# The remaining query pieces of a product-key expert layer, computed inside the making of the gate matrix

### What does this kernel compute?

```python
def _peer(x, w_q, sub_keys, u, v):
    def one(xb):                                   # 128 tokens at a time
        qh = (xb @ w_q).reshape(PEER_TOKENS, PEER_HEADS, 2, PEER_HALF)       # 8 heads, 2 x 128
        s = jnp.einsum('thpd,hpnd->thpn', qh, sub_keys).astype(jnp.float32)  # 128 sub-keys each
        s1, i1 = lax.top_k(s[:, :, 0], PEER_TOPK)  # 16
        s2, i2 = lax.top_k(s[:, :, 1], PEER_TOPK)
        cand = (s1[..., :, None] + s2[..., None, :]).reshape(...)
        sc, ci = lax.top_k(cand, PEER_TOPK)
        e = (index of the expert from i1, i2, ci)  # one of 16384
        gate = jax.nn.softmax(sc, axis=-1)
        ue, ve = u[e], v[e]
        act = jax.nn.gelu(jnp.einsum('thkd,td->thk', ue, xb), approximate=False)
        return jnp.einsum('thk,thkd->td', (gate * act).astype(ve.dtype), ve)
```

### What was edited?

The last pass is cut into units of half the size: 16 units of one column block of the query weights for two tiles each in the first layer, 8 units of two blocks for one tile in the second. All of them are now computed inside the making of G: every 6th step of the first layer and every 8th of the second, TensorE computes one unit's queries right behind the step's product, ScalarE moves them behind `move_G` of the same step, and the key scores and their move follow two and three steps later. None is ahead of G any more. The loads of the query weights are spread over the same steps. During the stream VectorE searches one small unit a block for 16 (8) blocks, where it was one large unit every other block. `EXP_GATHERED` is None, so `gate_exp(nd)` of the first gathered tile stands where it stood, behind the last `move_s`. The order on VectorE (all one-hots, then the search and the routing of the first gathered tile) and that on GpSimd are unchanged.

```diff
--- before.py
+++ after.py
@@ -1401,10 +1401,10 @@
         self.ng, self.nd = len(self.GT), len(self.DT)
         self.SEQ = self.DT + [self.GT[0]] + self.GT[:0:-1]
         self.passes = [[p] for p in range(self.nd + 1)] + [list(range(self.nd + 1, self.nt))]
-        self.units = [(p, m, 4 // len(self.passes[p])) for p in range(self.nd + 2)
-                      for m in range(0, 2 * PH, 4 // len(self.passes[p]))]
+        self.size = [4] * (self.nd + 1) + [2 // len(self.passes[-1])]
+        self.units = [(p, m, self.size[p]) for p in range(self.nd + 2) for m in range(0, 2 * PH, self.size[p])]
         self.first = [[u[0] for u in self.units].index(p) for p in range(self.nd + 2)] + [len(self.units)]
-        self.ahead = 2 if layer == 0 else 0
+        self.every = 32 * self.nd // (len(self.units) - self.first[self.nd + 1])
         self.homes = [t for t in self.DT + self.GT] + ([4, 5] if layer == 1 else [])
         self.total = self.ng * PICKS
         self.early = 0
@@ -1446,10 +1446,13 @@
     KIND1 = NTX
     REST = first[nd + 1]
     SEARCH2 = NU - REST
-    CAND2 = [0, 2 * SEARCH2, 44]
+    CAND2 = [0, SEARCH2, 44]
     EXP_BLOCK = [0, CAND2[1] + 7, CAND2[2] + 7]
     CHUNKS = 16 * (nd + 2)
-    CHUNKS_AHEAD = min(CHUNKS, plan.chunks_done(REST + plan.ahead - 1) + 3)
+    CHUNKS_AHEAD = 16 * (nd + 1) + 3
+    EVERY = plan.every
+    EXP_GATHERED = None
+    PER_UNIT = plan.size[-1]
 
     upto = plan.upto
 
@@ -1463,7 +1466,7 @@
         gelus = core.ring[:, 14336:14336 + 4 * nd * P].rearrange("p (a n) -> p a n", a=4)
         skT = work[:, 0:2048].rearrange("p (m n) -> p m n", n=KEYS)
         qT = work[:, 2048:3072].rearrange("p (a n) -> p a n", a=2)
-        sc2 = work[:, 3072:7168].rearrange("p (n x) -> p n x", x=512)
+        sc2 = work[:, 3072:7168].rearrange("p (n x) -> p n x", x=256)
         rows = work[:, 7168:9216].rearrange("p (a d) -> p a d", a=2)
         hotA = work[:, 7168:8704].rearrange("p (a t n) -> p a t n", a=HOTS, t=4)
         hotB = work[:, 8704:10240].rearrange("p (a t n) -> p a t n", a=HOTS, t=4)
@@ -1596,10 +1599,14 @@
                 load_u(j)
             for j in range(4):
                 load_v(j)
+            sent = CHUNKS_AHEAD
             for e in range(NE):
                 sp.wait_ge(S["Ge"], 4 * (e + 1))
                 sp.dma_start(gd[e], pieces[:, e % 2].rearrange("p j t -> p (j t)")).then_inc(s_piece[e % 2], 16)
-            for x in range(CHUNKS_AHEAD, CHUNKS):
+                while sent < CHUNKS and (sent - CHUNKS_AHEAD) // PER_UNIT * EVERY + EVERY <= 4 * (e + 1):
+                    load_wq(sent)
+                    sent += 1
+            for x in range(sent, CHUNKS):
                 load_wq(x)
             for i in range(2):
                 sp.wait_ge(s_piece[i], 16 * (NE // 2))
@@ -1790,17 +1797,24 @@
             if nd == 3:
                 gate_exp(2, pk[:, 0, 2])
             move_picks(1)
-            move_units(REST, REST + plan.ahead)
             weighted_hot(0)
             for d in range(nd):
                 for q in range(32):
-                    if d == 1 and q == 31 and nd == 3:
+                    if d == 1 and q == 0 and nd == 3:
                         move_picks(2)
                     if 32 * d + q + 1 < 32 * nd:
                         weighted_hot(32 * d + q + 1)
                     move_G(d, q)
-            move_units(REST + plan.ahead, NU)
-            gate_exp(nd, gate[:, 0])
+                    n = 32 * d + q
+                    if n % EVERY == EVERY - 1:
+                        move_q(REST + n // EVERY)
+                    if n % EVERY == 2 and n > EVERY:
+                        move_s(REST + n // EVERY - 1)
+                    if n == EXP_GATHERED:
+                        gate_exp(nd, gate[:, 0])
+            move_s(NU - 1)
+            if EXP_GATHERED is None:
+                gate_exp(nd, gate[:, 0])
             for i in range(2):
                 act.wait_ge(s_piece[i], 16 * (NE // 2))
             act.wait_ge(S["hspill"], 16 * nt)
@@ -2076,8 +2090,8 @@
             for step in range(13):
                 route_gathered(0, 0, nd, step)
             for j in range(NB):
-                if j % 2 == 0 and j // 2 < SEARCH2:
-                    search(REST + j // 2)
+                if j < SEARCH2:
+                    search(REST + j)
                 for g in range(1, ng):
                     if 0 <= j - CAND2[g] < 13:
                         if j == CAND2[g]:
@@ -2165,8 +2179,14 @@
                 for a in range(3):
                     last = nc.tensor.transpose(bank[:, 4 + d % 2, a * P:(a + 1) * P], pk[:, d % 2, a, :], core.ident[:])
                 last.then_inc(S["tpk"], 1)
-                if d < 2:
-                    pe.wait_ge(S["pT"], d + 1)
+                pe.wait_ge(S["pT"], d + 1)
+
+            def rest_of_scores(n):
+
+                if n % EVERY == EVERY - 1:
+                    queries(REST + n // EVERY)
+                if n % EVERY == 1 and n > EVERY:
+                    key_scores(REST + n // EVERY - 1)
 
             def build_G(d):
                 for q in range(32):
@@ -2179,6 +2199,7 @@
                         last = nc.tensor.matmul(bank[:, n % 4, :].rearrange("p (j t) -> p t j", t=4)[:, t, :],
                                                 hotA[:, n % HOTS, t, :], hotB[:, n % HOTS, t, :], start=True, stop=True)
                     last.then_inc(S["G"], 1)
+                    rest_of_scores(n)
 
             def score_block(j):
                 pe.wait_ge(s_u[j % 4], 16 * (j // 4 + 1))
@@ -2216,17 +2237,15 @@
             for p in range(2, nd + 1):
                 score_units(first[p], first[p + 1])
             turn_picks(1, first[nd + 1])
-            if plan.ahead:
-                score_units(REST, REST + plan.ahead)
             pe.wait_ge(S["fT"], nt)
             pe.wait_ge(S["gated"], nt)
             build_G(0)
             if nd == 3:
-                turn_picks(2, REST + plan.ahead)
+                turn_picks(2, REST + 32 // EVERY)
             for d in range(1, nd):
                 build_G(d)
             pe.wait_ge(S["pT"], nd)
-            score_units(REST + plan.ahead, NU)
+            key_scores(NU - 1)
             pe.wait_ge(S["sc"], NU)
             score_block(0)
             score_block(1)
```

### Where does the old version spend its time?

How to read it: one execution, slowest core, us unless ns; L and a number is a source line. 1 busy time by engine, 2 the same in 40 slices (tenths; PEclk the granted TensorE clock), 3 DMA queues, 4 the chain that set the end, 5 groups by cost and what they waited for, 6 DMA issues and landing times. The chain is left out here.

```text
span 4451.4 us, 46833 instructions
## 1 busy us (share of the span) xinstructions
PE 3835.7 (86%) x16385; PEld 2566.4 (58%) x16385; DVE 3085.2 (69%) x5492; ACT 1123.1 (25%) x3328; POOL 1616.2 (36%) x1125
## 2 busy tenths in 40 slices
PE   6985679888789989999999996889868889888987
PEld 4875657568564444454444443676756556555654
DVE  5868778468789997797777762153888966666663
ACT  2324323112941111111111112231191111111111
POOL 4225457100015555465555542200002444444431
PEclk7997889999999999999999997989999999999998
DMA  3110046547359999999999991203548999999995
GB/s 129 58 47 1 1 155 200 183 139 231 161 201 406 414 415 408 420 412 419 417 418 416 412 380 53 91 1 106 166 189 334 414 418 416 419 414 417 419 416 201
DMA packets 350600, 1214.99 MB, mean 273 GB/s; under 512 B 24928, under 2 KB 164384, under 8 KB 263328
## 3 DMA queue, kind: packets, MB, share of 16 engines
q0 software_dynamic: 92160, 671.13, 36.1%
q1 hardware_dynamic: 254464, 527.25, 32.6%
q10 hardware_dynamic: 3744, 13.63, 0.8%
HBM read 1160.43 MB, written 51.48 MB: 272 GB/s over the span
## 5 line engine op out<-in xcount | busy, mean ns | idle before, releaser
L2198 PE MATMUL peer_bank<-h,peer_work 128*128 128x512 f32 x2560 | 1199.3, 617 | 183.4 <-POOL peer_work L1660 183.2
L1649 POOL DMA_INDIRECT ring<-in_uv,peer_idx x508 | 728.7, 1434 | 1391.1 <-DVE peer_idx L1968 974.9
L2198 PEld LDWEIGHTS peer_bank<-h,peer_work 128*128 128x128 f32 x2560 | 504.3, 198 | 761.0 <-issue 536.4
L2038 DVE CUSTOM_DVE_ANT_0 ring<-ring,peer_fb 128x1024 f32<-128x1024 f32 x508 | 655.7, 1291 | 41.6 <-DMA ring<-in_uv,peer_idx 40.2
L2189 PE MATMUL peer_bank<-peer_fTD,h 128*128 128x384 f32 (+1 forms) x2048 | 576.7, 435 | 14.5 <-DMA h<-in_uT 13.1
L2189 PE MATMUL peer_bank<-peer_fTD,peer_work 128*128 128x384 f32 (+1 forms) x2048 | 572.2, 433 | 0.0
L2010 DVE SCALAR_TENSOR_TENSOR peer_acc<-ring,peer_wts,peer_acc 128x1024 f32<-128x1024 f32 x313 | 424.0, 1355 | 209.2 <-ACT peer_wts L1722 209.0
L1660 POOL TENSOR_TENSOR peer_work<-ring,peer_work 128x384 f32<-128x384 f32 (+1 forms) x256 | 253.3, 990 | 766.1 <-ACT ring L1763 419.6
L2189 PEld LDWEIGHTS peer_bank<-peer_fTD,h 128*128 128x128 f32 x2048 | 391.5, 191 | 218.8 <-issue 60.4
L2189 PEld LDWEIGHTS peer_bank<-peer_fTD,peer_work 128*128 128x128 f32 x2048 | 389.2, 190 | 203.6 <-issue 61.8
L1763 ACT ACTIVATE ring<-peer_bank 128x384 f32<-128x384 f32 (+1 forms) x256 | 111.6, 436 | 1427.5 <-PE peer_bank L2189 1427.5
(11 more groups left out here) (288 smaller groups left out, 5112.2 us busy)
## 6 DMA issues: line engine op xcount, KB each, us to landing
h<-in_vb SPq DMA_DIRECT2D x256, 512.0 KB, 9.2
peer_work<-in_wqm SPq DMA_DIRECT2D x144, 512.0 KB, 4.4
h<-in_uT SPq DMA_DIRECT2D x128, 512.0 KB, 9.7
peer_work<-in_uT SPq DMA_DIRECT2D x128, 512.0 KB, 8.3
att_ada<-in_ada_w SPq DMA_DIRECT2D x40, 1024.0 KB, 5.1
gd<-ring SPq DMA_DIRECT2D x40, 1024.0 KB, 3.8
peer_work<-gd SPq DMA_DIRECT2D x16, 1536.0 KB, 32.8
peer_work<-gd SPq DMA_DIRECT2D x16, 1024.0 KB, 26.9
```

What stands on the lines that cost most here:

```text
L1649: nc.gpsimd.indirect_dma_start(ring[plan.slot[p]], None, core.dram[f"uv{layer}"], bass.IndirectOffsetOnAxis(ap=idx[:, g % 2, k:k + 1], axi ...
L2038: nc.vector.tensor_tensor_reduce(u, u, fb[g % 2][:], 1.0, 0.0, ALU.mult, ALU.add, dots[:, g % 2, k:k + 1]).then_inc(S["dot"], 1)
L2198: last = nc.tensor.matmul(bank[:, 2 * d + half, :], W[:, j % 3, d * P:(d + 1) * P], v_slot[j % 4][:, half * 512:half * 512 + 512], start=( ...
```

### How fast was the old version?

| | before |
|---|---|
| median of 3 runs | 4443.82 us |
| profiled execution, its own time | 4453.44 us |
| span of the profiled execution | 4451.4 us |
| mean granted TensorE clock | 0.939 of full |
| PE busy | 3835.7 us (86%) |
| DVE (VectorE) busy | 3085.2 us (69%) |
| ACT (ScalarE) busy | 1123.1 us (25%) |
| POOL (GpSimd) busy | 1616.2 us (36%) |

### What did the forecast say?

ScalarE was taken to pace the making of G, and VectorE's routing behind the last one-hot to start the stream. First layer +36 us, second +25 us, perhaps a few for the clock: 4505 us, between 4475 and 4525.

### What happened to the run time?

The edit cost 1.1% of the run time.

The changed kernel takes 4490.44 us (median of 4 runs, 4486.77 to 4494.24) against 4443.3 us of the kernel before on the same chip (4 runs, 4442.41 to 4448.77). The ratio is 1.0106 with a 95% interval of 1.0094 to 1.0118: 47 us slower.

The account below looks back on a forecast made before the run.

Parts of the forecast that it names:

- The growth of a step: Making of G: a 3.5 us unit stalls ScalarE, then TensorE; the step grows about 3.0 us, plus 0.3 for the score's move.
- The delay of the last one-hot: Making of G: 15 units x 3.3 = 50 us, minus 7 for G's earlier start; second layer 7 x 3.5 = 25 us.
- Taking the queries from behind G gives back two short waits in the first layer and nothing in the second: Behind G: first layer loses waits of 4.81 us (exponential) and some 2 us (G's load); second layer's 38 us give nothing.
- Both shifts pass into the streams whole: Start of the streams: +36 us and +25 us pass on whole, as the first weighed block waits for the routing.
- TensorE's clock: Second layer's routing: TensorE stands idle through most of it; should its clock fall, a few us more.

### Why was the prediction right, and where it was off?

The main cause of the measured 47 us: the small query units, put inside the making of the gate matrix, delay VectorE's last one-hot tile, and with it the routing of the first gathered tile, on which the gathers and the first weighed block of each stream wait. With the units taken out of that loop and put ahead of it and behind it again, their half size kept, the kernel took 4441.6 us against 4447.6 of the kernel before, timed beside it. With seven of eight matmuls of these units left out, but every move and semaphore kept, it took 4428.5 us, 62 us less than the changed kernel.

**The growth of a step, forecast 3.3 us: right.** ScalarE weights the one-hots and moves the products back to back, 1.65 us a step, and so sets the pace. TensorE computes the new unit ahead of the next product, and ScalarE's move of it stands ahead of its next weighting. Six steps took 13.1 us instead of 9.9, so a unit costs 3.2 us, with 2.57 us of it an idle ScalarE ahead of the move. The Trainium skill, "Trainium Architecture — The Big Picture", section "What this means for kernel authors", calls the engines independent processors, where one blocks another only through a semaphore between them; the trace agrees: ScalarE idles 2.57 us because its move of the queries waits for TensorE, and its next weighting, which stands behind that move, then starts with no wait of its own.

**The delay of the last one-hot: right, slightly over.** Forecast 50 us for 15 units less 7 us for the earlier start in the first layer; measured 47.3 us of longer making (202.8 from the first product to the last one-hot, 155.4 before) less 7.4 us. Forecast 25 us for 7 units in the second, at 3.5 us each and not the 3.3 of the first layer, with no reason given; measured 23.4 us (123.8 against 100.4), or 3.3 a unit.

**Taking the queries from behind G gives back two short waits in the first layer and nothing in the second: right.** VectorE's own work from its last one-hot to the index list is 48.1 us in both layers after the change. Before, it was 52.9 us in the first layer, with 4.8 us of waiting for the exponential, and 48.1 us in the second, with none, although TensorE computed queries until 3375. That work was in the shadow of the routing. The second short wait, forecast 2 us for the load of G's first part, is in the trace of before as 2.39 us of GpSimd ahead of its first weighed block, and is gone after. The index list came 35.2 us later in the first layer, the first value block 32.7 us (forecast 36).

**"Both shifts pass into the streams whole": wrong.** The first layer's stream began 32.7 us late, but the second layer began to make G only 22.9 us late (3257.14 against 3234.26): 9.8 us given back. The second layer added 23.9 us, so its stream began 46.8 us late, and its last value block ended 40.9 us late (4466.51 against 4425.65): 5.9 us given back. So 32.7 + 23.9 - 15.7 = 40.9 us, the difference of the two spans. Of the 20 us by which the forecast of 61 lies above that, 16 are this step and 4 the sizes of the delays.

Where the time came back is only in part known. Before, the fifth block of each stream waited 8.7 and 4.4 us for expert rows whose loads stood behind the queries; after, gate-matrix pieces and rows of the first blocks were issued at 1304 to 1316 and 3391 to 3401, while VectorE still routed, and these waits are gone. The Trainium skill, "DMA: Bandwidth & Descriptors", section "Anatomy of one DMA — SWDGE (gpsimd) path", says that the DMA engines do not wait on semaphores, the issuing sequencer does ahead of them; the trace agrees: in the first layer SyncE's queue held the first load of gate pieces back until the last scores were made, to 1306.02 us before the change (1.6 us ahead of the index list) and to 1304.03 after it (39 us ahead). In the first layer the issue of the fifth block's rows then took 35.0 us before the change, beside gathers that had begun at 1308.86, and 6.0 us after it, long before the gathers. But the idle stretch is not the whole of it. In the trace of the kernel with the half-sized units behind G again, which has no such stretch, the same waits were only 0.3 and 1.3 us. Against that trace the changed kernel's first stream began 31.6 us late and its second making of G 28.3 us, its second stream 52.2 us late, and its span was 48.7 us longer: 3.3 and 3.5 us given back. So some 7 of the 15.7 us go with the idle stretch. The other 9 us are a difference between the kernel before and the one with half-sized units behind G, and its cause stays open; the profiled execution of the former took 10 us more than its kernel's median, so part of it may be that one execution. All these figures are of single traces, good to a few us.

**TensorE's clock: a small term.** While VectorE routes, TensorE idles, and the granted clock fell to its lower level, 1.2 GHz (0.50 in 3400 to 3430 us). The first value block after it took 8.31 us in the first layer, where it took 5.39 before the change; but with the half-sized units behind G again it took 8.21 us too, behind a wait of 7.5 us, and that kernel lost nothing. The Trainium skill, "TensorE: Matmul & The Clock Gate", section "What's actually happening", gives 1.2 and 2.4 GHz as the two levels; the rows agree. In the kernel before the first value block of the second layer stood behind a wait of 7.2 us and took 6.24 us, against 6.46 us now. So little of the loss is the clock's.

**The whole.** The likeliest time was named 14.6 us too long (4505 against 4490.4), inside the stated range. With the units inside G in the first layer only, the kernel took 4469.4 us, 21.8 us over the kernel before; the second layer's units make up the rest. The forecast rise was 61 us and the measured one 47: the growth of the loop was sized rightly, and the part passed on to the end was taken too large.

### What carries over to other kernels?

Work that fills an engine which is idle in the mean can still lengthen a loop: look at which engine has nothing between its instructions, and whether the new piece puts a wait into that engine's program order. And before moving work off the end of a stage, follow the chain that releases the next stage: here the second layer's 38 us of TensorE work behind G were free, since another engine's 48 us ran beside them. When a start moves, ask what the idle stretch lets the load queue finish, as a small part of the delay can come back there (here some 7 of 56 us). And hold such a small part against a second trace before giving it a cause.

### What had not been expected of the hardware

Traces of kernels whose program up to G is the same, as far as the last pass is not concerned, differ there by several us: the first product of G started at 1091.96 us in the changed kernel, and at 1084.9, 1086.9 and 1089.3 us in three variants that also have no unit ahead of G. Differences of a few us between stages of two single traces are therefore not evidence; the timed medians are.

Letting three blocks of each stream run during the routing, the first of them 43 us early, brought only 9 us. The streams run at 413 to 417 GB/s with the DMA engines always busy, and the gathers (671.13 of the program's 1214.99 MB) still had to wait for the index list, as had the fourth block; whether the bytes, the round of gather and sum or, in the first layer, TensorE's blocks set the amount stays open.
